# First weights split ahead of the input's parts, last half projection by row tile, normalization in four pieces

**Profiler page.** The page is one execution under the profiler, slowest core; times in us unless marked ns, Lnnn a source line. Parts: engine busy times, 40 slices in busy tenths (PEclk is TensorE's granted clock), DMA queues, the critical chain, the costliest instruction groups (busy, mean ns, idle before and its releaser), DMA issues.

```text
span 1512.8 us, 19530 instructions
## 1 busy us (share of the span) xinstructions
PE 1405.8 (93%) x7530; PEld 927.1 (61%) x7530; DVE 728.3 (48%) x909; ACT 628.5 (42%) x840; POOL 9.1 (1%) x23
## 2 busy tenths in 40 slices
PE   5987999999899878999999999999999999998777
PEld 4866788888789563357777334887345876333225
DVE  4666554544676354046676104897105896001006
ACT  4565544444463251035665004876005775002004
POOL 1000000000000000000000000000000000000000
PEclk9999999999999987999999999999999999999999
DMA  9932655555422464999767899999999999999992
GB/s 309 367 111 78 194 167 195 172 190 195 139 84 63 156 269 175 408 411 404 308 245 270 328 406 412 412 409 409 360 408 410 414 407 407 396 406 412 413 402 102
DMA packets 137066, 447.14 MB, mean 296 GB/s; under 512 B 8939, under 2 KB 13126, under 8 KB 124694
## 3 DMA queue, kind: packets, MB, share of 16 engines
q1 hardware_dynamic: 134592, 441.95, 76.7%
q0 software_dynamic: 928, 2.79, 0.7%
q10 hardware_dynamic: 1462, 1.21, 0.3%
HBM read 440.22 MB, written 1.05 MB: 292 GB/s over the span
## 4 chain that ended last, share of the span: by engine, by line
PE 80%; DMA 9%; DVE 4%; ACT 3%; issue 2%; SPq 2%; ACTq 0%; DVEq 0%
PE psum L550 18%; PE psum L551 17%; PE psum L552 17%; PE psum L911 16%; DMA weight_ring<-in_moe_w_gate 4%; DMA weight_ring<-in_moe_w_down 3%; DMA weight_ring<-in_moe_w_up 2%; SPq L398 1%; PE psum L1066 1%; PE psum L823 1%; PE psum L1080 1%; PE psum L976 1%; PE psum L575 1%; PE psum L862 1%; DVE weight_lo L1684 1%
## 5 line engine op out<-in xcount | busy, mean ns | idle before, releaser
L1219 ACT ACTIVATE weight_hi<-weight_ring 128x1024 fp32r<-128x1024 f32 x412 | 430.9, 1059 | 249.2 <-PE psum L552 237.9
L1684 DVE TENSOR_TENSOR weight_lo<-weight_ring,weight_hi 128x1024 fp32r<-128x1024 f32 x328 | 393.9, 1223 | 180.7 <-ACT weight_hi L1219 179.3
L911 PE MATMUL psum<-weight_ring,silu_gate 128*64 128x512 f32 x960 | 217.7, 605 | 10.7 <-DMA weight_ring<-in_moe_w_up 4.6
L550 PE MATMUL psum<-weight_hi,act_hi 128*128 128x512 f32 x448 | 181.6, 405 | 13.6 <-issue 5.6
L551 PE MATMUL psum<-weight_lo,act_hi 128*128 128x512 f32 x448 | 179.5, 401 | 0.0
L552 PE MATMUL psum<-weight_hi,act_lo 128*128 128x512 f32 x448 | 179.2, 400 | 0.0
L2228 DVE TENSOR_TENSOR hidden<-silu_gate,psum 128x512 f32<-128x512 f32 (+1 forms) x20 | 12.4, 621 | 335.2 <-PE psum L911 296.2
L911 PEld LDWEIGHTS psum<-weight_ring,silu_gate 128*64 128x64 f32 x960 | 67.5, 139 | 147.8 <-issue 131.2
L550 PE MATMUL psum<-weight_hi,job_act_hi 128*128 128x512 f32 x336 | 135.3, 403 | 0.0
L911 PE MATMUL psum<-weight_ring,hidden_T 128*64 128x512 f32 x560 | 127.0, 596 | 8.4 <-DMA weight_ring<-in_moe_w_down 7.9
L552 PE MATMUL psum<-weight_hi,job_act_lo 128*128 128x512 f32 x336 | 132.8, 395 | 0.0
(11 more groups left out here) (342 smaller groups left out, 1396.7 us busy)
## 6 DMA issues: line engine op xcount, KB each, us to landing
weight_ring<-in_moe_w_gate SPq DMA_DIRECT2D x112, 1024.0 KB, 18.3
weight_ring<-in_moe_w_up SPq DMA_DIRECT2D x112, 1024.0 KB, 18.3
weight_ring<-in_moe_w_down SPq DMA_DIRECT2D x112, 1024.0 KB, 16.3
weight_ring<-in_ffn_w_gate SPq DMA_DIRECT2D x14, 1024.0 KB, 5.1
weight_ring<-in_ffn_w_up SPq DMA_DIRECT2D x14, 1024.0 KB, 5.1
weight_ring<-in_ffn_w_down SPq DMA_DIRECT2D x14, 1024.0 KB, 5.1
weight_ring<-in_attn_w_qkv SPq DMA_DIRECT2D x12, 1024.0 KB, 14.4
weight_ring<-in_conv_w_pw SPq DMA_DIRECT2D x12, 1024.0 KB, 5.1
```

The lines of the kernel that those rows point to most:

```text
L550: pe.matmul(dst, ahi_, bhi_, start=first, stop=False, **kw)
L911: ins = pe.matmul(ps[halves[half], bank, :], lhs, raw(u)[:, half * CW:(half + 1) * CW], start=first, stop=last)
L1219: act.activation(whi[:, u % SPLIT, :], raw(u), ACT.Copy).then_inc(hi_done, 1)
L1684: dve.tensor_tensor(wlo[:, u % SPLIT, :], raw(u), whi[:, u % SPLIT, :].bitcast(F32), ALU.subtract).then_inc(lo_done, 1)
```

**Old kernel.**

| what | value |
|---|---|
| time, median of three | 1513.78 us (1512.96 to 1515.02) |
| profiled execution: its own time | 1514.95 us |
| profiled execution: span | 1512.8 us |
| TensorE busy | 1405.8 us (93%) |
| VectorE busy | 728.3 us (48%) |
| ScalarE busy | 628.5 us (42%) |
| granted TensorE clock, mean | 0.978 |
| HBM traffic | 440.22 MB read, 1.05 MB written |

**Computes.**

```python
# start of layer 0
h = rms_norm(x, mix_norm_g[0]);  qkv = h @ attn_w_qkv
# inside the convolution block of layer 1: normalization over the 1024 channels of each token
mu = mean(u, axis=-1);  xc = u - mu
y  = xc * rsqrt(mean(xc * xc, axis=-1) + LN_EPS) * g + b
u  = silu(y) @ w_pw2 + b_pw2
# end of layer 1
x = x + sigmoid(rms_norm(x, ple_gate_norm_g[1]) @ ple_w_gate[1]) * e
```

**Change tried.**

- SyncE issues the two pieces of the first projection chunk before it waits for the constants, and ScalarE and VectorE split the first two units before the parts of the input. A small product of the lambda vectors on VectorE moves to a later chunk.
- In the last column half of the last gate projection TensorE runs all four units for row tile 0, then all four for row tile 1; the sigmoid of tile 0 waits for tile 0 alone.
- TensorE sums channel blocks 0 to 5 before the last convolution block and blocks 6 and 7 after it. VectorE subtracts the mean straight out of PSUM, with the scale in the same instruction, in four pieces of two blocks; ScalarE squares in four pieces, and TensorE sums the squares as the pieces come.

```diff
+            columns(U_QKV // 2, wqkv, 0)
             sp.wait_ge(consts_in, 16 * N_CONSTS)
-            for c in range(NQKV):
+            for c in range(1, NQKV):
                 columns((U_QKV + 4 * c) // 2, wqkv, c)
...
+            def linear_tiles(first, banks, j):
+                for t in range(T):
+                    rows = slice(t * P, (t + 1) * P)
+                    for i in range(4):
+                        u = first + i
+                        if t == 0:
+                            wait_unit(u, j)
+                        for k in range(2):
+                            kt, cols = 2 * i + k, slice(k * CW, (k + 1) * CW)
+                            ins = three(ps[:, banks + t, :], ahi[:, kt, rows], alo[:, kt, rows],
+                                        whi[:, u % SPLIT, cols], wlo[:, u % SPLIT, cols], kt == 0, kt == KT - 1)
+                        if t == T - 1:
+                            ins.then_inc(unit_used, 1)
+                    if t == 0:
+                        ins.then_inc(tile_done, 1)
...
                 for c in range(NO):
+                    if last and c == NO - 1:
+                        linear_tiles(u_gate + 4 * c, banks + 2 * c, j)
+                        break
...
+            def token_sums(blocks):
+                for ch in blocks:
+                    pe.wait_ge(convp_done, ch + 1)
+                    last = pe.matmul(ps[:, 0, 0:S], ones[:, :], cy[:, ch, :], start=ch == 0, stop=ch == KT - 1)
+                return last
...
                 last.then_inc(conv4_used, 1)
-
-            pe.wait_ge(glu_done, 2)
-            for ch in range(KT):
-                pe.wait_ge(convp_done, ch + 1)
-                last = pe.matmul(ps[:, 0, 0:S], ones[:, :], cy[:, ch, :], start=ch == 0, stop=ch == KT - 1)
-            last.then_inc(mean_ready, 1)
+                if ch == KT - 2:
+                    token_sums(range(KT - 2))
+            token_sums(range(KT - 2, KT)).then_inc(mean_ready, 1)
             for b in range(KT):
-                pe.wait_ge(csq_done, b // 4 + 1)
+                pe.wait_ge(csq_done, b // 2 + 1)
...
             act.activation(std, ssum, ACT.Sqrt, bias=eps, scale=1.0 / D).then_inc(first_std, 1)
+            split.to(2)
             act.wait_ge(vecs_done, 1)
...
             def gate_sigmoid(i, c, q, j, banks=4):
-                act.wait_ge(unit_used, after(q + 1, JOB, j))
+                by_tile = i == 1 and c == NO - 1
...
                 for t in range(T):
+                    if by_tile and t == 0:
+                        act.wait_ge(tile_done, 1)
+                    elif by_tile or t == 0:
+                        act.wait_ge(unit_used, after(q + 1, JOB, j))
...
-            act.wait_ge(mean_ready, 1)
-            act.activation(xn[:, 0, 0:S], ps[:, 0, 0:S], ACT.Copy, scale=1.0 / D).then_inc(mean_done, 1)
-            for b in range(2):
+            for b in range(4):
                 act.wait_ge(cent_done, b + 1)
-                act.activation(csq[:, 4 * b:4 * b + 4, :], cy[:, 4 * b:4 * b + 4, :],
+                act.activation(csq[:, 2 * b:2 * b + 2, :], cy[:, 2 * b:2 * b + 2, :],
                                ACT.Square).then_inc(csq_done, 1)
...
             dve.sem_inc(vecs_done, 1)
+            split.to(2)
...
-            dve.wait_ge(mean_done, 1)
-            for b in range(2):
-                dve.tensor_tensor(cy[:, 4 * b:4 * b + 4, :], cy[:, 4 * b:4 * b + 4, :],
-                                  xn[:, 0:1, 0:S].broadcast_to([P, 4, S]), ALU.subtract).then_inc(cent_done, 1)
+            dve.wait_ge(mean_ready, 1)
+            for b in range(4):
+                pair = cy[:, 2 * b:2 * b + 2, :]
+                dve.scalar_tensor_tensor(pair, ps[:, 0:1, 0:S].broadcast_to([P, 2, S]), -1.0 / D, pair,
+                                         ALU.mult, ALU.add).then_inc(cent_done, 1)
```

More of the change, by code:

```diff
@@ L274, in program @@
         mean_ready = sem("mean_ready")
-        mean_done = sem("mean_done")
         cent_done = sem("centred_done")
@@ L320, in program @@
         act_seq = sem("act_seq")
+        tile_done = sem("gate_tile_done")
         out_ready = sem("out_ready")
@@ L772, in _, with gate @@
             feed_forward(U_FFN, 0, None, None, dense_side, gap=2)
-            def gate(u_gate, stage, j, late, banks=4):
+            def gate(u_gate, stage, j, late, banks=4, last=False):
                 for c in range(NO):
+                    if last and c == NO - 1:
+                        linear_tiles(u_gate + 4 * c, banks + 2 * c, j)
+                        break
                     for n in range(4):
@@ L1208, in _ @@
                 x_transpose(5, half, 0)
-            gate(U_GATE1, 7, last, lambda c: None, 0)
+            gate(U_GATE1, 7, last, lambda c: None, 0, last=True)
         @block.scalar
@@ L1748, in _ @@
             dve.sem_inc(vecs_done, 1)
+            split.to(2)
             for half in range(2):
                 lo_half(0, half, vec(V_MIX))
-            dve.wait_ge(late_in, 16 * N_LATE)
-            own.step(dve.tensor_tensor(lamv[:, 0:4:2, :], lamv[:, 0:4:2, :], lamv[:, 1:4:2, :], ALU.mult))
-            dve.reduce_sum(lamsum, lamv[:, 0:4:2, :], AX).then_inc(lam_part, 1)
             for c in range(NQKV):
@@ L1758, in _ @@
                 pair = ps[:, 2 * (c % 2):2 * (c % 2) + 2, :]
+                if c == 4:
+                    dve.wait_ge(late_in, 16 * N_LATE)
+                    own.step(dve.tensor_tensor(lamv[:, 0:4:2, :], lamv[:, 0:4:2, :], lamv[:, 1:4:2, :], ALU.mult))
+                    dve.reduce_sum(lamsum, lamv[:, 0:4:2, :], AX).then_inc(lam_part, 1)
                 split.to(q + 4)
```

**After the run.** The kernel needs nearly the same time, 0.25% less.

| what | before | after |
|---|---|---|
| median, 20 runs each | 1513.2 us (1507.8 to 1515.51) | 1508.03 us (1503.02 to 1513.13) |
| ratio after to before | | 0.9975, 95% interval 0.9965 to 0.9985 |
| profiled execution: own time | 1514.95 us | 1507.28 us |
| profiled execution: span | 1512.8 us | 1505.4 us |
| granted TensorE clock, mean | 0.978 | 0.982 |

The change makes the kernel faster, by 3.8 us (2.3 to 5.3 us) by the ratio. The medians differ by 5.2 us and the two profiled spans by 7.4 us, which flatters it: single runs of one kernel lie up to 10 us apart. Of the 7.4 us, 3.8 can hardly be the change's: the stage of the experts took 908.9 us instead of 911.2, and from its end to the first sigmoid behind the last product it took 26.7 us instead of 28.2, as it also did with only the start or only the normalization changed.

The account below looks back on a forecast made before the run. The prediction held that the path to the end runs through all three touched places, with TensorE's work unchanged. Its terms summed as 1513.8 - 3.5 - 2.0 - 1.4 = 1506.9 us, range 1503.8 to 1510.2.

Parts of the forecast that it names:

- the end's (1.4 us): After the last product: one tile left instead of two, so the end comes at 1508.9 instead of 1510.30 us, 1.4 us less.
- the normalization's (2.0 us): Between channel sums and squares' sums: shorter gap, perhaps closer sums, less an uncovered copy; counted as 2.0 us.
- the start's (3.5 us): At the first product: weights asked for earlier bring it from 19.38 to near 15.4 us; with some constants' delay, 3.5 us counted.
- The first megabytes should land by about 11 us: At the start: weights asked for at 5.55 instead of 9.54 us land by about 11 us, so splits precede the input parts.
- The delay of the constants: At the start: some delay of the constants behind the early weights was called likely; 3.5 us was counted for the start.
- The gap in the normalization: From channel sums' end to squares' sums' begin: quarters and no ScalarE copy shrink it from 2.8 to about 1.5 us.
- The finer pieces may let the sums of squares run closer together: In the normalization: finer pieces may also tighten the 5.41 us of sums; no separate size was given.
- Moving six of eight sums ahead of the last block: At the last convolution block: the move only reorders a busy engine and uncovers about 0.2 us of that block's copy.
- An earlier start carries through: Stages between start and end shift as a whole, since the experts' weight stream waits for ring slots; no separate size.
- The way to a slower end: Constants 5 us or more late, and conv slots freed 2.8 us later delaying experts: near 1517 us; slower had chance 0.03.

**Why the prediction was right, and where it was not.**

Forecast were 1506.9 us and a gain of 6.9 us; measured were 1508.03 us and a gain of 3.8 us (2.3 to 5.3) by the ratio of 0.9975. That the median lies only 1.1 us from the forecast is in part luck: the medians of before and after differ by 5.2 us, more than the ratio gives. The direction was right. Of the three terms the end's (1.4 us) was right, the normalization's (2.0 us) came as 1.1 to 1.4, and the largest, the start's (3.5 us), as about 1.

**The main cause of the gain** is two shorter chains in which TensorE had nothing to do. At the end one row tile instead of two follows the last product: from the first sigmoid behind that product to the end of the span it takes 4.8 us instead of 6.1. In the normalization the gap from the channel sums to the sums of the squares shrank from 2.8 to 1.4 us, of which 0.6 us is paid back by the reordered sums. From the second half of the convolution to the experts' rows it took 61.2 us in the kernel after (503.87 to 565.03) instead of 62.2 (505.10 to 567.31), with a wait of 0.4 us for the convolution's input within it, and 60.9 us with the normalization's part alone: it saves 1.1 to 1.4 us. The start adds 0.5 us at the first product and about 1 us by the first transposes of the queries. These begin, in the kernel before, in the kernel after and with the start's part alone, at:

```profile
39.06 0.87 PE psum L679 x8
```

```profile
38.11 0.87 PE psum L696 x8
```

```profile
37.10 0.87 PE psum L680 x8
```

In three other kernels with the start unchanged it was 38.03, 38.62 and 38.87 us, as the slow products at the start last for a longer or shorter time (see the last section). So the means are 38.6 us unchanged and 37.6 changed, while one pair of traces shows little. Together the three places give 3 to 4 us. Each part alone gave a ratio that includes 1 (1.0002, 1.0 and 0.9993, each with some 0.0013 to either side); added up these are a gain of 0.8 us, with some 3.4 us to either side. So the split rests on the traces; only the whole is resolved by the times, and a share of the experts' stage in it is not excluded.

**"The first megabytes should land by about 11 us": wrong, and this is the step that failed.** The forecast took the 5.2 us that the input's megabyte needed and placed it behind 5.55 us, when SyncE is free. The first megabyte landed at 14.6 us (14.25 with the start's part alone), and ScalarE, which now splits it first, began the input's parts at 16.5 us instead of 13.4. So of the 3.5 us counted 0.5 came at the first product. What held the megabytes up were GpSimd's small loads (four of lambda vectors and two of the router, 32 KB and less each), in flight at the same time: they were issued from 2.44 to 6.1 us, and the last of them took 7.4 us to land. With them issued only after the first weight split, in one trace, the megabyte landed by 10.8 us and the first product came at 15.57, near the 15.4 of the forecast. Halving the data ahead of the constants did not do that (13.8 us). The Trainium skill's page "DMA: Bandwidth & Descriptors", section "Queues, rings and completion order", says that each DMA engine takes turns between the queues that have work for it, a packet at a time; the trace agrees in that loads of another queue slowed these, with engines over 90% busy at 148 GB/s instead of 397; the turns themselves are not to be seen in it.

**The delay of the constants: small, as said.** The first transposes of them began at 10.45 us instead of 9.57, the input's transposes at 12.48 instead of 12.19. With the start's part alone it was 9.78 and 11.96 us, and with the start unchanged up to 10.04 us, so most of it is not the change's.

**The gap in the normalization: right.** The forecast said about 1.5 us instead of 2.8 between the channel sums and the sums of the squares. It was 1.4 in the kernel after, with the normalization's part alone (1.44) and with all channel sums behind the last block (1.4).

**"The finer pieces may let the sums of squares run closer together": the saving is there, the reason is not.** The forecast priced the shorter gap (1.3 us) and the uncovered copy (0.2 us), which gives 1.1 us; the other 0.9 us of its 2.0 stood for this step, and no row gave it a price. The eight sums of the squares took 5.41 us before and 3.72 after. Busy times by stretch (the third number from the end is the granted clock, then the DMA engines' busy share and GB/s), before:

```profile
522.80:525.60 2.80, 0.01 (x1) 0.01 (x1) 2.36 (x2) 1.44 (x2) 0.00 (x0) 1.00 1.03 421
525.60:531.00 5.40, 5.40 (x16) 4.13 (x16) 0.00 (x0) 2.34 (x2) 0.00 (x0) 0.68 1.03 416
```

with the old normalization (in the kernel with one megabyte ahead of the constants):

```profile
521.30:524.10 2.80, 0.00 (x1) 0.00 (x1) 2.36 (x2) 1.44 (x2) 0.00 (x0) 1.00 1.03 421
524.10:527.80 3.70, 3.70 (x16) 2.96 (x16) 0.00 (x0) 2.34 (x2) 0.00 (x0) 1.00 1.03 420
```

The same sums in the same two pieces, after the same 2.8 us in which TensorE had no work, once at a mean clock of 0.68 and once at 1.00. It is the clock (1.2 GHz in part of the stretch against 2.4 GHz), and with the old gap it fell in three of five traces. With the new gap of 1.4 us it fell in none of three; that is too few to tell whether the shorter gap keeps it up. Behind the sums the projection then started with 9 slow products before, and with 13 both in the kernel after and in the one just shown, which gives 0.8 us back. From the end of the channel sums to the experts' rows it took 44.5 us before (522.8 to 567.3), 43.7 in the one just shown (521.3 to 565.0), and 42.3 in the kernel after (522.8 to 565.0). The last two had the same clock throughout, so 1.4 us are the shorter gap; the 0.8 us between the first two are the clock alone, and come to the old normalization too when the clock holds.

**Moving six of eight sums ahead of the last block "reorders a busy engine, uncovers about 0.2 us": right in kind, 0.6 us in size.** With all eight sums behind the last block, the last two blocks and the sums took 10.8 us instead of 11.4. In the new order the copy of the last block (0.47 us) stands between that block and its sum.

**The end: right.** One sigmoid, one product and one addition less behind the last matrix product were to save 1.4 us; it was 1.3 in the kernel after and 1.4 with that part alone; the regrouped products did not wait, as TensorE was busy for the whole of the 11.2 us before.

**"An earlier start carries through": right as far as tested.** With 18.6 us of products that nobody reads in the normalization the kernel took 19.4 us (14 to 25) more, so a shift there passes through the experts. For the way from the start to the convolution there is one trace, with GpSimd's small loads issued later: 6.4 us at the first transposes of the queries were still 6.0 us at the second half of the convolution.

**The way to a slower end** that the forecast named, near 1517 us, needed constants 5 us late, and slots of the weight ring that come free later and delay the experts. The constants were at most 0.9 us late, and the stage of the experts took 908.9 us instead of 911.2, so no such delay shows.

**What to carry to other kernels.**

Before a large load is moved to an earlier place, look at what else the DMA engines carry there: small loads of another queue can hold it up by microseconds (here 164 KB in six loads moved a landing from 10.8 to 14.6 us), and an engine that takes the load's split first passes the wait on to all behind it. Count a tail by what follows the last product: finishing one of two tiles early took away that tile's share (1.3 of 6.1 us). Where single runs differ by ten microseconds, effects of one or two are read in their stretch of the trace, and a large artificial delay shows whether they reach the end.

**What the runs showed of the hardware.**

Whether TensorE's clock falls after a short pause varies: 2.8 us without work were followed by 5.41 us for the eight sums in three traces and by 3.72 us in two, with the same instructions; 1.4 us without work were followed by 3.72 us in all three traces that have them. After 5.6 us without work the products were slow in every trace, for 7 to 13 products of 0.43 us instead of 0.235. The Trainium skill's page "TensorE: Matmul & The Clock Gate", section "What's actually happening", calls the number of slow products variable from run to run; the traces agree.

At the start it differs likewise. Before, TensorE stood idle for 3.9 us ahead of the first product and ran at 0.50 of full speed for 5.6 us,

```profile
19.40:25.00 5.60, 5.60 (x13) 4.41 (x14) 3.24 (x3) 1.06 (x3) 0.00 (x0) 0.50 1.05 387
```

while with GpSimd's loads later the first product (15.57 us) overlapped the last transposes (12.25 to 15.93), and the clock stayed at 1.00:

```profile
15.60:24.00 8.40, 8.40 (x38) 6.86 (x37) 6.91 (x10) 5.21 (x7) 0.26 (x1) 1.00 1.04 294
```

So a first product that came 3.8 us earlier became 6.4 us by the first transposes of the queries (32.70 instead of 39.06 us) in that one trace. With the start unchanged the stretch from the first product to these transposes took from 18.5 us (with the end's part alone) to 19.7 us (before) by itself; in this trace it took 17.1.
